# One of four gated one-hot copies moves from the Scalar engine to GpSimd

**Profiler page.** One profiled execution on the slowest core, in us unless ns is written; L12 is line 12 of the kernel. 1 busy time (PEld: TensorE's weight loads), 2 busy tenths in 40 slices (PEclk: granted clock), 3 DMA queues, 4 the chain that ended last, 5 costly groups with the idle time before them and its releaser, 6 DMA issues.

```text
span 3362.3 us, 61353 instructions
## 1 busy us (share of the span) xinstructions
PE 3238.4 (96%) x19666; PEld 2847.8 (85%) x19666; DVE 2313.4 (69%) x4737; ACT 1873.7 (56%) x3496; POOL 390.9 (12%) x518
## 2 busy tenths in 40 slices
PE   7899999999989999999999989999999999989999
PEld 7789987998978898889888878888789888878887
DVE  4666665665989645675888896666746888896665
ACT  4653355444624545555666695555655666785554
POOL 0200020000000000001333350000001333330000
PEclk9999999999999999999999999999999999999999
DMA  6245553555546452545555505555535555416554
GB/s 227 69 157 183 186 173 108 199 183 179 173 133 201 151 182 79 180 137 177 186 184 185 187 1 187 193 193 193 169 104 182 184 184 187 138 33 206 193 193 150
DMA packets 149257, 547.16 MB, mean 163 GB/s; under 512 B 16650, under 2 KB 16698, under 8 KB 148608
## 3 DMA queue, kind: packets, MB, share of 16 engines
q1 hardware_dynamic: 143136, 521.21, 45.8%
q0 software_dynamic: 5984, 24.08, 2.1%
HBM read 542.01 MB, written 3.20 MB: 162 GB/s over the span
## 4 chain that ended last, share of the span: by engine, by line
PE 62%; issue 20%; DVE 7%; ACT 6%; POOL 4%; POOLq 0%; ACTq 0%; DMA 0%; DVEq 0%
PE bank L554 18%; PE bank L556 17%; PE bank L555 17%; POOL parts L3963 4%; ACT first_hot_gated L4102 2%; DVE ring_low L486 2%; PE bank L1278 1%; PE bank L2248 1%; PE bank L636 1%; ACT ring_high L480 1%; PE bank L4021 1%; PE bank L1426 1%; DVE acc L2320 1%; PE bank L2449 1%; PE bank L1415 1%
## 5 line engine op out<-in xcount | busy, mean ns | idle before, releaser
L486 DVE TENSOR_TENSOR ring_low<-ring,ring_high 128x1024 fp32r<-128x1024 f32 x943 | 1144.1, 1222 | 472.9 <-ACT ring_high L480 468.1
L480 ACT ACTIVATE ring_high<-ring 128x1024 fp32r<-128x1024 f32 x943 | 981.0, 1051 | 106.6 <-PE bank L556 84.5
L3998 PE MATMUL bank<-h_feat,ring_high 128*128 128x512 f32 x2048 | 723.9, 399 | 0.0
L554 PE MATMUL bank<-h_feat,ring_high 128*128 128x256 f32 x1984 | 572.7, 289 | 19.0 <-DVE ring_low L486 14.9
L3999 PE MATMUL bank<-h_feat,ring_low 128*128 128x256 f32 x2048 | 575.3, 281 | 0.0
L555 PE MATMUL bank<-h_feat,ring_low 128*128 128x256 f32 x1984 | 565.4, 285 | 0.0
L556 PE MATMUL bank<-h_feat,ring_high 128*128 128x256 f32 x1984 | 565.4, 285 | 0.0
L554 PE MATMUL bank<-ring_low,hid_high 128*128 128x512 f32 x1280 | 499.5, 390 | 5.2 <-DVE hid_low L4250 3.6
L556 PE MATMUL bank<-ring_high,hid_high 128*128 128x512 f32 x1280 | 499.5, 390 | 0.0
L555 PE MATMUL bank<-ring_high,hid_low 128*128 128x512 f32 x1280 | 499.3, 390 | 0.0
L3998 PEld LDWEIGHTS bank<-h_feat,ring_high 128*128 128x128 f32 x2048 | 385.0, 188 | 96.1
(11 more groups left out here) (562 smaller groups left out, 4232.7 us busy)
## 6 DMA issues: line engine op xcount, KB each, us to landing
ring<-stream SPq DMA_DIRECT2D x994, 512.0 KB, 3.3
row<-rows POOLq DMA_DIRECT2D x15, 512.0 KB, 5.5
bias_c<-bias_by_distance POOLq DMA_DIRECT2D x1, 3072.0 KB, 21.2
x_kept<-x_tok POOLq DMA_DIRECT2D x2, 1024.0 KB, 5.9
x_tok<-x_kept POOLq DMA_DIRECT2D x2, 1024.0 KB, 6.0
bias_a<-bias_by_distance POOLq DMA_DIRECT2D x1, 1536.0 KB, 15.7
x_tok<-x POOLq DMA_DIRECT2D x1, 1024.0 KB, 5.6
mem<-mem POOLq DMA_DIRECT2D x1, 1024.0 KB, 10.3
```

The costliest lines, as they stand in the source:

```text
L480: A.activation(self.high[:, g % HIGH, :], self.ring[:, g % RING, :], ACT.Copy).then_inc(self.rounded, 1)
L486: V.tensor_tensor(self.low[:, g % RING, :], self.ring[:, g % RING, :], self.high[:, g % HIGH, :].bitcast(F32), ALU.subtract).then_inc(self ...
L554: T.matmul(out, lh, rl, start=start, stop=False, **kw)
L3998: T.matmul(out[:, :], wh[:, at], c.ht_both[:, :, n, :], start=n == 0, stop=False, skip_group_check=True)
```

**Starting point.**

| | before |
|---|---|
| median of 3 runs | 3365.03 us (3364.28 to 3365.14) |
| the profiled execution | 3364.09 us, its span 3362.3 us |
| TensorE busy over the span | 96% |
| Vector, Scalar, GpSimd busy over the span | 69%, 56%, 12% |
| the stretch, first layer, 1937 to 2021 us: TensorE, Vector, Scalar, GpSimd busy | 73.55, 82.64, 81.34, 43.06 us of 84 |
| the stretch, second layer, 2924 to 3008 us: the same | 73.36, 82.64, 81.78, 43.10 us of 84 |
| granted TensorE clock in both stretches | 1.00 |

**Reference program.**

```python
def peer_ffn(x, norm_ffn, w_query, sub_keys, expert_down, expert_up):
    ...
        top_s, top_c = lax.top_k(cand, PEER_TOPK)
        idx = (jnp.take_along_axis(i1, top_c // PEER_TOPK, axis=-1) * PEER_N_KEYS
               + jnp.take_along_axis(i2, top_c % PEER_TOPK, axis=-1))
        g = jax.nn.softmax(top_s.astype(jnp.float32), axis=-1)
        u = jnp.take(expert_down, idx, axis=0)
        act = jax.nn.gelu(jnp.einsum('btd,bthkd->bthk', xi, u).astype(jnp.float32))
        v_sel = jnp.take(expert_up, idx, axis=0)
        return jnp.einsum('bthk,bthkd->btd', (g * act).astype(xi.dtype), v_sel)
```

**Modification.** GpSimd makes the last of the four scaled copies (k = 3) with a `tensor_scalar` after its own copy of the second keys; the Scalar engine makes the other three. TensorE waits for a new semaphore, `hot_gated_pool`, as well, and GpSimd waits once, before the first group, for the transposed weights (`t_keys`).

```diff
@@ Peer.__init__
+        self.pool_gated = c.span("hot_gated_pool", self.groups)
@@ Peer.pool
         self.pool_rest(G)
+        G.wait_ge(*self.t_keys.end())
         for b in range(self.groups):
             self.pool_second(G, b)
@@ Peer.pool_second
         G.tensor_copy(self.hot2[b % self.SETS][:, :, :], view(self.hot[b % self.SETS], P * self.GROUP,
                                                               [[1, self.GROUP], [self.GROUP, P]])).then_inc(self.hot2_made.sem, 1)
+        k = self.GROUP - 1
+        G.tensor_scalar(self.gated[b % self.SETS][:, k, :], self.hot[b % self.SETS][:, 0, :, k],
+                        self.sel[:, b * self.GROUP + k:b * self.GROUP + k + 1], None,
+                        ALU.mult).then_inc(self.pool_gated.sem, 1)
@@ Peer.pe, product
             T.wait_ge(*nth(self.hot_gated, b, i, BANKS))
+            T.wait_ge(*nth(self.pool_gated, b, i, BANKS))
@@ Peer.act, gate
-            for k in range(self.GROUP):
+            for k in range(self.GROUP - 1):
                 ins = A.activation(self.gated[b % self.SETS][:, k, :], self.hot[b % self.SETS][:, 0, :, k], ACT.Copy,
```

**Predicted.** The Vector engine was taken to set the pace where keys are built. A loss of 0.19 to 0.27 us a group over 128 groups gave 24 to 35 us, less 1 for the ends: 3394 us, range 3373 to 3412.

**Effect.** Slower: a run takes 1.4% more time than it did.

The kernel with the change takes 3412.00 us (median of 4 runs, 3408.86 to 3413.69) against 3365.09 us beside it (4 runs): a ratio of 1.0136, 95% interval 1.0124 to 1.0149. The forecast was 3394 us, within 3373 to 3412; the median lies on the upper edge.

A forecast was written before the change was run, and what follows sets the result against it.

The forecast's parts named there:

- What bounds the stretch before: Key-building stretch: Vector engine sets the pace, 1.27 us a group; one Scalar copy less saves only some 0.5 us a layer.
- the ends: Ends of each layer's key-building stretch: latency saved by one Scalar copy less, some 0.5 us a layer, 1 in the sum.
- the disturbance between keys and GpSimd: Keys beside a GpSimd copy: keys go from 0.685 to 1.12 to 1.14 us, the copy from 0.65 to 1.03 to 1.13.
- The size of the new instruction: GpSimd's added scaled copy, 128 columns: estimated at 0.40 us, from 0.276 us for two columns and the copy's rate.
- Both run at about 0.6 of their speed: Keys and GpSimd overlapping: both slowed to 0.6; 0.52 us of GpSimd work lasts 0.87 and costs the keys 0.35 us.
- The way to the other side: New copy doesn't disturb the keys, Scalar engine the true limit: up to 0.05 us less a group, kernel at 3359 us.

**Why the prediction was right, and what was wrong in its sum.**

**The main cause.** The change costs 47 us because GpSimd's reading instructions and the Vector engine's building of the one-hot keys can't run at the same time, but for some 0.12 us at each change from one to the other. In the kernel before, a group took 1.27 us: the keys 0.746 us with 0.06 us of waiting, beside a GpSimd copy that mostly fitted next to the multiplication. With the second GpSimd instruction GpSimd's two take 1.18 us alone, which would still fit, but the keys of each group keep GpSimd out for another 0.44 us: the scaled copy takes 1.05 us instead of the 0.60 it takes alone, GpSimd has no gap left, and a group takes 1.62 us. GpSimd has become what sets the pace. In the first layer the keys are held up as well (1.10 us instead of 0.75), in the second they aren't (0.76) and the Vector engine waits 0.27 us for TensorE's product instead; both stretches last 106 us. 128 groups times 0.35 us is 45 us; the two stretches grew by 45.9 us together. With the Scalar engine still making all four copies and GpSimd making one more of the same shape that TensorE doesn't wait for, the kernel took 3402.9 us, so most of the loss needs no new wait of TensorE; the other 9 us weren't taken apart. With two memsets in its place, which read nothing, it took 3357.5 us and the keys 0.685 us, so one more GpSimd instruction isn't what costs, and instructions that read nothing don't hold up the keys. The memsets take 0.37 us, though, where the scaled copy takes 0.60; what a load of the same length that reads nothing would cost wasn't measured.

**What bounds the stretch before: right.** I said that the Vector engine sets the pace and that a shorter Scalar engine gives back nothing but latency at the ends of the stretch, some 1 us in all. With the fourth Scalar copy left out altogether and GpSimd as before, the kernel took 3366.1 us (ratio 1.0002, interval 0.9993 to 1.0011), with the Scalar engine waiting 0.25 us in each group. The 1 us for the ends wasn't to be seen.

**That the cost is the disturbance between keys and GpSimd: right.** The prediction said that the keys and GpSimd's instructions slow each other down. But I put the whole cost on the Vector engine's keys and kept it as the limit, where in fact GpSimd, held out by the keys, became the limit. The disturbance was read from the start of the stretch in the kernel before, where the keys took 0.685 us alone and 1.12 to 1.14 us beside a copy.

**The size of the new instruction: too small.** I estimated 0.40 us for the scaled copy by adding the plain copy's rate per column to the 0.276 us that a two-column one takes. It takes 0.60 us alone. From 2 to 128 columns it gains 0.326 us, 2.6 ns a column, where the plain copy can't take more than 0.65 / 512 = 1.3 ns. This is the term that put the forecast 18 us low: the loss stood at 0.19 to 0.27 us a group where 0.35 was measured.

**"Both run at about 0.6 of their speed": wrong as a mechanism.** In the kernel after, the one that begins first runs at its full pace and the other waits for nearly all that is left of it. The plain copy takes 0.64 us beside the keys when it begins 0.1 us earlier, and 1.04 us when it begins 0.14 us later. Read from these rows, a group takes GpSimd's own pair (1.18 us) plus the time for which the keys keep it out. With bf16 keys that is 0.44 us (1.62 - 1.18). With keys built from f32 column numbers, which take 0.53 us more alone (1.21 against 0.68), that gives 2.15, and 2.16 was measured in one run, 3479.7 us. With the 0.40 us that I had assumed, this would have given 0.98 + 0.44 = 1.42 us a group, 0.15 more than before, about 3384 us. My sharing at 0.6 with the true 0.60 us would have given (1.25 - 0.53) / 0.6 = 1.20 us of overlap, 0.41 us more a group and about 3417 us (both are estimates worked out from these numbers). So the two errors had opposite signs, and the forecast's nearness owes something to that. The measured median, 3412.00 us, lies on the very edge of the range that was given, 3373 to 3412 us: the direction and the disturbance were foreseen, but that the range held was luck.

The Trainium skill, "SBUF — State Buffer", section "Who interferes with whom", states the exclusion, though not the length of a group: the Vector engine's second set of SBUF ports is the only one that GpSimd has, and it is locked for a whole instruction; a Vector instruction with two SBUF inputs contends with a GpSimd instruction that reads SBUF, "not with one that only writes it", and the order of issue decides who blocks. The rows here agree, but for the 0.12 us or so by which the waiting one ends earlier than it would if nothing of it could run beside the other: the keys read two tensors from SBUF and are held up, the multiplication has one input in PSUM and takes 0.67 to 0.69 us with or without GpSimd beside it, the memsets don't hold up the keys, and whichever of the keys and a GpSimd copy begins first keeps its own time.

**The way to the other side: it didn't come, and its number was nearly met by another kernel.** I had put 3359 us on a new copy that doesn't disturb the keys, with the Scalar engine as the true limit. The copy does disturb them, and leaving out a Scalar copy gave nothing back. The two memsets gave 3357.5 us with all four Scalar copies in place, by undoing the disturbance that the kernel before has already; that the two numbers lie close together is chance.

**What to carry to other kernels.**

An engine with 43 us of work in an 84 us stretch isn't free if its instructions exclude those of the engine that sets the pace. Before moving work to GpSimd, look for rows of the pacing Vector instruction that overlap a GpSimd one and rows that don't; if they differ, add up the GpSimd instructions and that Vector instruction as one queue, and compare it with the present pace. The sum is somewhat too high: it gives 1.18 + 0.685 = 1.87 us here where 1.62 was measured, and 1.18 + 1.21 = 2.39 with the slower keys where 2.16 was measured, so some 0.24 us a group, 0.12 at each of the two changes of turn, has to be taken off. And measure the new instruction at its own shape: a rate per column taken from a plain copy was 0.20 us short on a scaled one of 128 columns.

**What the runs showed that was not expected.**

Adding two useless memsets to the kernel before (0.37 us of GpSimd work a group) made it 7.9 us faster (interval of the ratio 0.9969 to 0.9988). With them the GpSimd copy no longer begins 0.46 us before the next keys but 0.23 us after them, and does the waiting itself, on an engine that had the time to give (0.61 us idle in each group before, none after): the keys went from 0.746 to 0.685 us and a group from 1.27 to 1.21 us, which is both the Vector engine's undisturbed pair and the Scalar engine's four copies. That the shift and not something else about the memsets does it was read from the order of the rows, and wasn't tried in another way.

A wait of one of these two engines for the other is shown as busy time. In the first layer's stretch of the kernel with the change, the Vector engine and GpSimd both read 20.00 us of 20 with no idle time, and only the durations (1.10 against 0.685 us, 1.05 against 0.60 us) tell it.
